# The late mixers of a two-block network: norms earlier among the fillers, decay levels reordered, head squares on ScalarE

## The chip, the cores and the metric

The kernel runs on one core of a Trainium2 chip. The core has five engines that work side by side: TensorE (PE, matrix products into PSUM), VectorE (DVE), ScalarE (ACT), GpSimd (POOL) and SyncE (SP, which here issues loads). The metric is the device time of one execution in microseconds (us); less is better.

## What is computed

The reference passes 256 tokens of width 1024 through two blocks of two layers each. Every layer is a mixer, a layer norm, a feed-forward part and a layer norm. The second block is the one that matters here: in both of its layers the mixer joins a gated linear attention (GLA, four heads) with a spatial gating unit (SGU), and the feed-forward part is a retrieval of experts ("PEER").

```python
def _mixer(x, w_in, w_gate_up, b_gate, gla_norm_g, sgu_ln_g, sgu_ln_b, sgu_w, sgu_b, w_out):
    h = x @ w_in
    q, k, v, r, a, su, sv = jnp.split(h, splits, axis=-1)
    logg = jax.nn.log_sigmoid((a @ w_gate_up + b_gate).astype(jnp.float32)) / GLA_GATE_NORMALIZER
    ...
    o = _gla_chunked(q, k, v, logg.reshape(B, S, GLA_HEADS, GLA_DK))
    o = _rms_norm(o, gla_norm_g).reshape(B, S, GLA_WIDTH) * jax.nn.silu(r)
    g = _spatial_gating(su, sv, sgu_ln_g, sgu_ln_b, sgu_w, sgu_b)
    return jnp.concatenate([o, g], axis=-1) @ w_out
```

GLA is o_t = q_t S_t with a state S that decays per channel. `_spatial_gating` normalizes gelu(sv) over its 512 channels (a row norm), mixes positions, and multiplies with gelu(su).

## The kernel before

Every weight matrix comes from HBM in tiles of 128x1024. SyncE loads them in one fixed order into a ring of three raw buffers. ScalarE copies each half tile (128x512) into a rounded high part (a "split", line 518), and GpSimd or VectorE subtracts it from the raw values to get the low part (line 545); in the mixers GpSimd does all of them. TensorE multiplies high by high, high by low and low by high (line 604). The halves live in a ring of five, so a split waits until TensorE has used the half five places before, and a raw buffer is loaded again when GpSimd has done the second subtraction of its tile. ScalarE and VectorE call `fed(n)` at written places of their programs; it advances a tile count and does all splits that this count allows. `split_next(n)` does at most n splits under the present count. Each engine runs its own program strictly in order, and semaphores join them.

`MixerS` (line 2322) is the mixer of the second block, run for layer 0 and layer 1. Its four methods `pe`, `act`, `dve` and `pool` are the programs of the engines. After the projections of q, k and the gate comes a loop that all engines walk in the same way (`steps(8, 3, len(FILLERS))`, line 181). The decay of the linear attention is built in eight levels, one for each entry of SIZES (line 2319): level j compares positions whose blocks of SIZES[j] tokens are neighbours. For a level, VectorE makes exponents from the cumulated gates (`dve_decays`, line 2615), ScalarE takes their Exp, VectorE multiplies q and k with them (`dve_factors`, line 2623), TensorE forms the products of the level (`pe_pairs`, line 2458), and VectorE copies these under a mask into the attention weights AA (`dve_weights`, line 2636). In turn i of the loop the engines do the decays of level i, the factors of level i-1 and the products and weights of level i-2, and then some of the fillers. These are pieces of other work, handed out evenly over the ten turns: FILLERS (line 2325) lists the projections su, sv, v and r (two k-tiles of 128 each, line 604 on TensorE, one `fed` on ScalarE and VectorE), the row norms of sv for the two halves of the tokens ("norm", `dve_norm`, line 2649, with its Sqrt on ScalarE between the variance and the reciprocal), and the two gates ("gate", `dve_gate`, line 2662). "norm" is nothing on TensorE.

After the loop come two more r steps, the transposes of the gated half of y (`take_quarter_act` and `take_quarter_dve` write their high and low parts hH and hL), the attention output "s.o" (PSUM, one bank for each half of the tokens), and the product with w_out. It runs over its eight k-tiles in the order OUT_LAST = 4, 5, 6, 7, 0, 1, 2, 3: the first four need only the gated half, and ahead of k=0 the attention half of y is normalized by head, multiplied with silu(r) and transposed. Of this, ScalarE does silu(r), the splits and the square root, and VectorE the rest:

```python
            dve.cp(self.y[:, t, 0:512], o, ("drained", ("s.o", n, t)))
            dve.tt(self.sq, o, self.y[:, t, 0:512], ALU.mult, ("drained", ("s.o", n, t)))
            dve.rsum(rms[:, t, 0:4], self.v3(self.sq))
            dve.ts(rms[:, t, 4:8], rms[:, t, 0:4], 1.0 / 128.0, EPS, ALU.mult, ALU.add, ("s.rv", n, t))
```

In the profile the tensors of the mixer lie in "arena", PSUM banks are "ps", and VectorE's helpers give lines 95 (product of two tensors), 100, 105 (product of three) and 111 to 144; ScalarE's give 159 and, with an accumulator, 161.

Of the kernel before, what the change touches and what calls it, by code (L numbers as in the profile page):

```python
# [10 lines left out]
U32 = mybir.dt.uint32  # L11
ALU = mybir.AluOpType
ACT = mybir.ActivationFunctionType
# [26 lines left out]
def bc(ap, pos, n):  # L40
    dims = [list(x) for x in ap.ap]
    dims.insert(pos, [0, n])
    return bass.AP(ap.tensor, ap.offset, dims)
# [728 lines left out]
def take_quarter_dve(dve, S, t, k0, *name, aside=False):  # L772
    b = S.bank[(*name, t, k0)]
    hi, lo = (S.aside[:, 0], S.aside[:, 1]) if aside else (S.hH[:, k0:k0 + 4], S.hL[:, k0:k0 + 4])
    dve.wait_ge(S.acted, *name, "hH", t, k0)
    dve.tt(lo[:, :, 128 * t:128 * t + 128], b.rearrange("p (k t) -> p k t", k=4),
           hi[:, :, 128 * t:128 * t + 128].bitcast(F32), ALU.subtract,
           (*name, "hL", t, k0), ("drained", (*name, t, k0)))
# [1537 lines left out]
        pool.fed(2 + len(MOE_TILES))  # L2316


SIZES = (128, 64, 32, 16, 8, 4, 2, 1)


class MixerS:


    FILLERS = [("su", i) for i in range(1, 4)] + [("sv", i) for i in range(4)] + [("v", i) for i in range(3)] + \
        [("norm", 0), ("v", 3), ("norm", 1), ("r", 0), ("gate", 0), ("r", 1), ("gate", 1)]

    def __init__(self, S, layer):
        self.S, self.layer = S, layer
        R = Room(S.arena, 10240)  # L2330
        self.aux = S.aux_views(S_AUX)
        self.qT = R.get(2, 256)
        self.kT = R.get(2, 256)
        self.QF = [R.get(2, 256) for _ in range(2)]
        self.KF = [R.get(2, 256) for _ in range(2)]
        self.bT = R.get(2, 256)
        self.aT = R.get(256)
        self.lev = R.get(8, 128)
        self.lg = R.get(2, 256)
        self.lt = R.get(2, 256)  # L2340
        self.vv = R.get(2, 512)
        self.rr = R.get(2, 512)
        self.su = R.get(2, 512)
        self.sv = R.get(2, 512)
        self.AA = R.get(3, 512)
        self.tq = [R.get(256) for _ in range(2)]
        self.tk = [R.get(256) for _ in range(2)]
        self.sq = R.get(512)
        self.y = R.get(2, 1024)
        self.rms = R.get(2, 16)  # L2350
        self.wa = S.nw[:, 0:256].rearrange("p (k a f) -> p k a f", k=8, a=2)
        self.swT = self.aux["swT"].rearrange("p (g t) -> p g t", g=4)
        self.norm_in = 4 if layer == 0 else 6
        self.norm_out = 5 + 2 * layer

    def pe(self, pe):
# [21 lines left out]
        for c in range(2):  # L2378
# [4 lines left out]
                   ("s.b", n, c))  # L2383
        for k, j in steps(8, 3, len(self.FILLERS)):
            if k == 2:
# [7 lines left out]
            elif k == "fill":  # L2393
                what, i = self.FILLERS[j]
                if what == "su":
# [74 lines left out]
    def act(self, act):  # L2470
        S, n = self.S, self.layer
        act.load(f"lev{n}", self.lev.rearrange("p l t -> p (l t)"), S.dram["lev"])
        act.log_exp()
        self.act_qk(act, 0)
        if n == 0:
            self.act_qk(act, 1)
        act.wait_ge(S.product, "s.a", n)
        act.cp(self.aT[0:32, :], S.bank["s.a", n][0:32, 0:256], ("s.aT", n), ("drained", ("s.a", n)))
        if n == 1:
            self.act_qk(act, 1)  # L2480
        for i in (2, 3):
            self.act_qk(act, i)
        act.wait_ge(S.vdone, "s.lt", n)
        act.act(self.lt, self.lt, ACT.Exp, scale=-1.0)
        act.act(self.lt, self.lt, ACT.Ln, ("s.lt", n), bias=1.0)
        act.fed()
        for k, j in steps(8, 3, len(self.FILLERS)):
            if k == 0:
                act.wait_ge(S.vdone, "s.t", n, j)
                act.act(self.tq[j % 2], self.tq[j % 2], ACT.Exp)  # L2490
                act.act(self.tk[j % 2], self.tk[j % 2], ACT.Exp, ("s.t", n, j))
            elif k == "fill":
                what, i = self.FILLERS[j]
                if what in ("su", "sv", "v", "r"):
                    act.fed()
                if (what, i) == ("sv", 2):
                    act.wait_ge(S.product, "s.su", n)
                    for t in range(2):
                        act.act(self.su[:, t, :], S.accs[2 * t], ACT.Gelu, ("s.su", n, t))
                elif (what, i) == ("v", 0):  # L2500
                    act.wait_ge(S.product, "s.sv", n)
                    for t in range(2):
                        act.act(self.sv[:, t, :], S.accs[2 * t + 1], ACT.Gelu, ("s.sv", n, t))
                elif (what, i) == ("r", 0):
                    act.wait_ge(S.product, "s.v", n)
                    for t in range(2):
                        act.cp(self.vv[:, t, :], S.accs[2 * t], ("s.v", n, t))
                elif what == "norm":
                    act.wait_ge(S.vdone, "s.nv", n, i)
                    st = S.st[:, 32 * i:32 * i + 32]  # L2510
                    act.act(st[:, 3:4], st[:, 2:3], ACT.Sqrt, ("s.nv", n, i))
        act.act(S.warm, S.eps, ACT.Silu)
        act.fed(2)
        act.wait_ge(S.product, "s.r", n)
        for t in range(2):
            act.act(self.rr[:, t, :], S.accs[2 * t + 1], ACT.Silu, ("s.r", n, t))
        for t in range(2):
            take_quarter_act(act, S, t, 4, "s.yT", n)
        act.act(S.warm, S.eps, ACT.Sqrt)
        act.fed()  # L2520
        for t in range(2):
            act.wait_ge(S.vdone, "s.rv", n, t)
            act.act(self.rms[:, t, 8:12], self.rms[:, t, 4:8], ACT.Sqrt, ("s.rv", n, t))
        act.fed(3)
        for t in range(2):
            take_quarter_act(act, S, t, 0, "s.yT", n)
        act.fed(2)
# [11 lines left out]
    def dve(self, dve):  # L2539
        S, n = self.S, self.layer  # L2540
# [25 lines left out]
        for c in range(2):  # L2566
            dve.wait_ge(S.product, "s.b", n, c)
            dve.cp(self.bT[:, c, :], S.bank["s.b", n, c][:, 0:256], ("drained", ("s.b", n, c)))
        for k, j in steps(8, 3, len(self.FILLERS)):
            if k == 0:  # L2570
# [5 lines left out]
            else:  # L2576
                what, i = self.FILLERS[j]
# [6 lines left out]
        S.vdone.at["s.AA", n] = S.vdone.at["s.w", n, 7]  # L2584
        dve.fed(2)
        for t in range(2):
            dve.wait_ge(S.acted, "s.r", n, t)
            dve.tt(self.v3(self.rr[:, t, :]), self.v3(self.rr[:, t, :]), bc(aux["glag"], 1, 4), ALU.mult)
        for t in range(2):
            take_quarter_dve(dve, S, t, 4, "s.yT", n)  # L2590
        for t in range(2):
            o, rms = S.bank["s.o", n, t], self.rms
            dve.wait_ge(S.product, "s.o", n, t)
            dve.cp(self.y[:, t, 0:512], o, ("drained", ("s.o", n, t)))
            dve.tt(self.sq, o, self.y[:, t, 0:512], ALU.mult, ("drained", ("s.o", n, t)))
            dve.rsum(rms[:, t, 0:4], self.v3(self.sq))
            dve.ts(rms[:, t, 4:8], rms[:, t, 0:4], 1.0 / 128.0, EPS, ALU.mult, ALU.add, ("s.rv", n, t))
        dve.fed(4)
        for t in range(2):
            yy, rms = self.y[:, t, 0:512], self.rms  # L2600
            dve.wait_ge(S.acted, "s.rv", n, t)
            dve.rcp(rms[:, t, 12:16], rms[:, t, 8:12])
            dve.tt(self.v3(yy), self.v3(yy), bc(rms[:, t, 12:16], 2, 128), ALU.mult)
            dve.tt(yy, yy, self.rr[:, t, :], ALU.mult, ("s.y", n, t))
        for t in range(2):
            take_quarter_dve(dve, S, t, 0, "s.yT", n)
        dve.fed(4)
# [7 lines left out]
    def dve_decays(self, dve, j):  # L2615
        S, n, size = self.S, self.layer, SIZES[j]
        tq, tk = self.tq[j % 2], self.tk[j % 2]
# [5 lines left out]
    def dve_factors(self, dve, j):  # L2623
        S, n, size = self.S, self.layer, SIZES[j]
        tqv = self.tq[j % 2].rearrange("p (n j) -> p n j", j=size)
# [10 lines left out]
    def dve_weights(self, dve, j):  # L2636

        S, n = self.S, self.layer
        if j == 0:
            dve.wait_ge(S.product, "s.p", n, 0, 0)  # L2640
            dve.cp(self.AA[:, 2, :], S.bank["s.p", n, 0, 0], ("s.w", n, j), ("drained", ("s.p", n, 0, 0)))
            return
        mask = bc(self.lev[:, j - 1, :].bitcast(U32), 1, 4)
        for t in range(2):
            dve.wait_ge(S.product, "s.p", n, j, t)
            dve.where(self.v3(self.AA[:, t, :]), mask, self.v3(S.bank["s.p", n, j, t]), ("s.w", n, j),
                      ("drained", ("s.p", n, j, t)))
# [620 lines left out]
```

## Time and profile before

| | us |
|---|---|
| median of 3 runs | 3053.72 (3052.47 to 3058.9) |
| span of the profiled execution | 3052.3 |
| TensorE busy | 2927.8 (96%) |
| VectorE busy | 2215.8 (73%) |
| ScalarE busy | 1846.0 (60%) |
| GpSimd busy | 1113.1 (36%) |
| mean granted clock of TensorE | 0.974 |

The span is from the first to the last instruction of the one execution that was traced, and what lies around it is small: the median is 1.4 us longer. Busy shares are means over stages with different limits, so a stage is read by itself: which wait ends last there. The chain that ended last is followed back from the end of the program. The granted clock is a share of full speed.

### The profile page before, as it was taken

Reading aid. Unit: us, or ns where it says so; the run is one execution under the profiler, and the core shown is the slowest. Engines: PE = TensorE matmul, PEld = TensorE weight load, DVE = VectorE, ACT = ScalarE, POOL = GpSimd, SP = SyncE. Lnnn points to the kernel's source line nnn. Section 1 sums busy time; section 2 is a strip of 40 time slices with the busy share of each in tenths; the row PEclk is TensorE's granted clock in tenths of the full one; section 3 lists DMA queues with packets and bytes.
Section 4 is the critical chain, followed back from the end, with each engine's and each line's share of the span. In section 5 each row is a group of like instructions: output and inputs, shape, how many; then the busy total and the mean of one; then the engine's idle time right before and its main releaser. Section 6 shows DMA issues by size and latency. Waiting matters only on the chain.

```text
span 3052.3 us, 47543 instructions
## 1 busy us (share of the span) xinstructions
PE 2927.8 (96%) x17218; PEld 2563.9 (84%) x17218; DVE 2215.8 (73%) x4106; ACT 1846.0 (60%) x2949; POOL 1113.1 (36%) x945
## 2 busy tenths in 40 slices
PE   8989999897999998899999999998999999999998
PEld 8768888776788876699999988887789999988887
DVE  4569999435899976677677587776669677667777
ACT  5658888444688875555666555554555666555554
POOL 4520000341100004588877610002578877720010
PEclk9979999898899998999999999999999999999999
DMA  6359999541799973357666777775346666676776
GB/s 222 114 198 360 375 370 367 193 168 52 261 372 368 374 292 106 115 178 227 204 203 202 224 242 241 243 241 194 111 160 219 210 202 203 205 249 242 241 242 204
DMA packets 203993, 701.70 MB, mean 230 GB/s; under 512 B 23602, under 2 KB 24754, under 8 KB 203504
## 3 DMA queue, kind: packets, MB, share of 16 engines
q1 hardware_dynamic: 170640, 619.07, 59.4%
q10 hardware_dynamic: 21056, 40.07, 3.5%
q0 software_dynamic: 12064, 39.52, 3.3%
q8 instruction: 138, 2.26, 0.3%
q14 instruction: 95, 0.78, 0.1%
HBM read 659.77 MB, written 38.80 MB: 229 GB/s over the span
## 4 chain that ended last, share of the span: by engine, by line
PE 91%; DVE 5%; ACT 2%; DMA 1%; issue 1%; POOL 0%; ACTq 0%; DVEq 0%; SPq 0%
PE ps L604 90%; PE ps L615 2%; DVE hrow L105 1%; DVE arena L95 1%; DVE ps L105 0%; DVE hL L95 0%; ACT splitb L518 0%; DMA hrow<-in_x_rows 0%; ACT arena L159 0%; DVE arena L100 0%; ACT hH L159 0%; POOL splitb L545 0%; DVE arena L105 0%; DMA rawb<-in_s_out 0%; DMA rawb<-in_peer_u 0%
## 5 line engine op out<-in xcount | busy, mean ns | idle before, releaser
L518 ACT ACTIVATE splitb<-rawb 128x512 fp32r<-128x512 f32 (+1 forms) x1306 | 826.3, 638 | 761.9 <-PE ps L604 657.0
L545 POOL TENSOR_TENSOR splitb<-rawb,splitb 128x512 fp32r<-128x512 f32 x739 | 955.5, 1306 | 768.1 <-ACT splitb L518 756.8
L604 PE MATMUL ps<-hH,splitb 128*128 128x256 f32 x5248 | 993.1, 286 | 14.8 <-DVE hL L95 9.7
L604 PEld LDWEIGHTS ps<-hH,splitb 128*128 128x128 f32 x5248 | 841.9, 194 | 21.8 <-issue 9.5
L604 PE MATMUL ps<-splitb,hid 128*128 128x512 f32 x3444 | 788.8, 389 | 0.9 <-issue 0.9
L604 PEld LDWEIGHTS ps<-splitb,hid 128*128 128x128 f32 x3444 | 646.1, 188 | 136.7 <-ACT hid L159 1.7
L604 PE MATMUL ps<-hL,splitb 128*128 128x256 f32 x2624 | 747.3, 285 | 0.0
L545 DVE TENSOR_TENSOR splitb<-rawb,splitb 128x512 fp32r<-128x512 f32 (+1 forms) x567 | 394.0, 715 | 181.0 <-ACT splitb L518 179.9
L604 PEld LDWEIGHTS ps<-hL,splitb 128*128 128x128 f32 x2624 | 508.5, 194 | 0.4
L604 PE MATMUL ps<-experts_r 128*128 128x512 f32 (+2 forms) x1364 | 338.7, 398 | 15.3 <-ACT experts_r L159 9.0
L604 PEld LDWEIGHTS ps<-experts_r 128*128 128x128 f32 (+1 forms) x1364 | 256.7, 195 | 71.1 <-ACT experts_r L159 7.5
L3041 POOL DMA_DIRECT2D aux<-spill x128 | 69.1, 540 | 593.4 <-DVE hid L95 587.0
L95 DVE TENSOR_TENSOR arena<-ps,arena 128x256 f32<-128x256 f32 (+3 forms) x308 | 133.2, 432 | 207.3 <-ACT arena L159 163.0
L518 ACT ACTIVATE splitb<-experts 128x1024 fp32r<-128x1024 f32 (+1 forms) x214 | 205.3, 966 | 88.9 <-PE ps L604 88.8
L545 POOL TENSOR_TENSOR splitb<-experts,splitb 128x512 fp32r<-128x512 f32 (+1 forms) x49 | 67.8, 1398 | 514.9 <-ACT splitb L518 460.7
L545 DVE TENSOR_TENSOR experts_r<-experts,experts_r 128x1024 fp32r<-128x1024 f32 x164 | 199.1, 1223 | 24.6 <-ACT experts_r L518 19.9
L545 DVE TENSOR_TENSOR splitb<-experts,splitb 128x1024 fp32r<-128x1024 f32 x165 | 200.4, 1224 | 18.1 <-ACT splitb L518 15.0
L159 ACT ACTIVATE arena<-ps 128x256 f32<-128x256 f32 (+3 forms) x411 | 169.6, 413 | 67.2 <-ACT gb L159 30.6
L604 PE MATMUL ps<-splitb,experts_r 128*128 128x512 f32 x828 | 208.3, 396 | 0.2
L604 PE MATMUL ps<-splitb,hH 128*128 128x512 f32 x608 | 197.9, 407 | 7.6 <-DVE hL L95 6.3
L518 ACT ACTIVATE experts_r<-experts 128x1024 fp32r<-128x1024 f32 x168 | 176.8, 1059 | 43.8 <-PE ps L604 43.5
L604 PEld LDWEIGHTS ps<-splitb,experts_r 128*128 128x128 f32 x828 | 153.9, 188 | 36.6 <-POOL splitb L545 1.0
(171 smaller groups left out, 3183.8 us busy)
## 6 DMA issues: line engine op xcount, KB each, us to landing
rawb<-in_peer_u SPq DMA_DIRECT2D x256, 512.0 KB, 3.9
rawb<-in_peer_v SPq DMA_DIRECT2D x256, 512.0 KB, 4.3
experts<-in_moe_gu SPq DMA_DIRECT2D x228, 512.0 KB, 5.4
experts<-in_moe_d SPq DMA_DIRECT2D x108, 512.0 KB, 5.3
rawb<-in_moe_gu SPq DMA_DIRECT2D x92, 512.0 KB, 5.4
aux<-spill POOLq DMA_DIRECT2D x128, 256.0 KB, 4.5
spill<-gb ACTq DMA_DIRECT2D x120, 256.0 KB, 4.1
rawb<-in_moe_d SPq DMA_DIRECT2D x52, 512.0 KB, 5.4
```

What stands on the lines that cost most here:

```text
L95: self.eng.tensor_tensor(o, a, b, op).then_inc(self.done.sem, self.done.step(*names))
L105: self.eng.scalar_tensor_tensor(out=o, in0=a, scalar=s, in1=b, op0=op0, op1=op1, accum_out=accum).then_inc(self.done.sem, self.done.step(* ...
L159: self.eng.activation(o, a, f, bias=bias, scale=scale).then_inc(self.done.sem, self.done.step(*names))
L518: self.eng.activation(S.split(m)[0], S.raw(n)[:, off:off + w], ACT.Copy).then_inc(S.hi.sem, S.hi.step(("half", m)))
L545: self.eng.tensor_tensor(l, raw, h.bitcast(F32), ALU.subtract).then_inc(self.low.sem, self.low.step(("half", m), *([("raw", n)] if last el ...
L604: return self.eng.matmul(o, w, x, start=start, stop=stop)
L615: return self.eng.transpose(o, a, self.S.ident)
L3041: pool.eng.dma_start(self.hb[i % 3], S.spill.ap()[n, i, :, :]).then_inc(ring.sem, ring.step(("back", i)))
```

## The change

It touches `MixerS` and SIZES alone. The fillers come in another order: both row norms stand after the first and the second v step. The levels run with block sizes 128, 64, 32, 16, 1, 2, 4, 8, and the mask is found by the size. In the output stage VectorE takes hL of the gated half ahead of its two products with the norm gains. The squares of s.o are summed by head on ScalarE (eight activations with an accumulator), which reads s.o from PSUM, ahead of its next splits; and y is formed by VectorE directly from s.o in PSUM, head by head, with the reciprocal norm as scalar and silu(r) times gain as second tensor. The buffer sq goes.

```diff
-SIZES = (128, 64, 32, 16, 8, 4, 2, 1)
+SIZES = (128, 64, 32, 16, 1, 2, 4, 8)
...
-    FILLERS = [("su", i) for i in range(1, 4)] + [("sv", i) for i in range(4)] + [("v", i) for i in range(3)] + \
-        [("norm", 0), ("v", 3), ("norm", 1), ("r", 0), ("gate", 0), ("r", 1), ("gate", 1)]
+    FILLERS = [("su", i) for i in range(1, 4)] + [("sv", i) for i in range(4)] + \
+        [("v", 0), ("norm", 0), ("v", 1), ("norm", 1), ("v", 2), ("v", 3),
+         ("r", 0), ("gate", 0), ("r", 1), ("gate", 1)]
...
         act.act(S.warm, S.eps, ACT.Sqrt)
+        for t in range(2):
+            act.wait_ge(S.product, "s.o", n, t)
+            for h in range(4):
+                act.eng.activation(self.y[:, t, 128 * h:128 * h + 128], S.bank["s.o", n, t][:, 128 * h:128 * h + 128],
+                                   ACT.Square, accum_out=self.rms[:, t, h:h + 1]).then_inc(
+                    act.done.sem, act.done.step(("s.ss", n, t)))
+            act.split_next(1)
         act.fed()
...
         for t in range(2):
+            take_quarter_dve(dve, S, t, 4, "s.yT", n)
+        for t in range(2):
             dve.wait_ge(S.acted, "s.r", n, t)
             dve.tt(self.v3(self.rr[:, t, :]), self.v3(self.rr[:, t, :]), bc(aux["glag"], 1, 4), ALU.mult)
         for t in range(2):
-            take_quarter_dve(dve, S, t, 4, "s.yT", n)
-        for t in range(2):
-            o, rms = S.bank["s.o", n, t], self.rms
-            dve.wait_ge(S.product, "s.o", n, t)
-            dve.cp(self.y[:, t, 0:512], o, ("drained", ("s.o", n, t)))
-            dve.tt(self.sq, o, self.y[:, t, 0:512], ALU.mult, ("drained", ("s.o", n, t)))
-            dve.rsum(rms[:, t, 0:4], self.v3(self.sq))
+            rms = self.rms
+            dve.wait_ge(S.acted, "s.ss", n, t)
             dve.ts(rms[:, t, 4:8], rms[:, t, 0:4], 1.0 / 128.0, EPS, ALU.mult, ALU.add, ("s.rv", n, t))
         dve.fed(4)
         for t in range(2):
-            yy, rms = self.y[:, t, 0:512], self.rms
+            o, rms = S.bank["s.o", n, t], self.rms
             dve.wait_ge(S.acted, "s.rv", n, t)
             dve.rcp(rms[:, t, 12:16], rms[:, t, 8:12])
-            dve.tt(self.v3(yy), self.v3(yy), bc(rms[:, t, 12:16], 2, 128), ALU.mult)
-            dve.tt(yy, yy, self.rr[:, t, :], ALU.mult, ("s.y", n, t))
+            for h in range(4):
+                cols = slice(128 * h, 128 * h + 128)
+                dve.stt(self.y[:, t, cols], o[:, cols], rms[:, t, 12 + h:13 + h], self.rr[:, t, cols], ALU.mult,
+                        ALU.mult, ("s.y", n, t), ("drained", ("s.o", n, t)), own=h == 0)
...
-        mask = bc(self.lev[:, j - 1, :].bitcast(U32), 1, 4)
+        mask = bc(self.lev[:, 7 - SIZES[j].bit_length(), :].bitcast(U32), 1, 4)
```

## Rows read from the trace of the kernel before

**Rows 1.** The page: chain that ended last, by engine; GpSimd's largest group.
```profile
PE 91%; DVE 5%; ACT 2%; DMA 1%; issue 1%; POOL 0%; ACTq 0%; DVEq 0%; SPq 0%
...
L545 POOL TENSOR_TENSOR splitb<-rawb,splitb 128x512 fp32r<-128x512 f32 x739 | 955.5, 1306 | 768.1 <-ACT splitb L518 756.8
```
**Rows 2.** TensorE's waits, first mixer, 1205 to 1275: total us, times, longest.
```profile
PE ps L604 <- DVE arena L95: 3.4, 2, 2.0
PE ps L604 <- DVE hL L95: 1.6, 2, 0.8
```
**Rows 3.** Windows, both mixers: busy us (x instructions) of each engine, PEclk, DMA share, GB/s.
```profile
1241.30:1243.60 2.30, 2.11 (x16) 1.62 (x16) 1.94 (x5) 0.00 (x0) 0.00 (x0) 1.00 0.47 175
1244.20:1247.60 3.40, 3.40 (x10) 2.64 (x9) 1.84 (x4) 0.63 (x1) 0.81 (x1) 0.50 0.00 0
...
2179.40:2186.40 7.00, 6.87 (x23) 5.39 (x24) 6.16 (x13) 2.48 (x4) 3.24 (x3) 0.51 0.24 75
```
**Rows 4.** TensorE in time: start, us, instruction [idle before]; levels 3 to 7.
```profile
1217.03 2.30 PE L604 MATMUL ps<-arena 64*128 64x128 f32 x16
...
1224.93 3.95 PE L604 MATMUL ps<-arena 64*128 64x128 f32 x32
...
1233.28 1.49 PE L604 MATMUL ps<-arena 64*128 64x128 f32 x12 [1.44 <-DVE arena L95]
...
1241.38 2.31 PE L604 MATMUL ps<-arena 64*128 64x128 f32 x16 [1.96 <-DVE arena L95]
...
2178.67 3.31 PE L604 MATMUL ps<-arena 64*128 64x128 f32 x16 [1.45 <-DVE arena L95]
```
**Rows 5.** ScalarE in time, first mixer, around the Exp of level 5.
```profile
1220.44 1.28 ACT L159 ACT_TABLE_LOAD   x1
1221.74 0.87 ACT L159 ACTIVATE arena<-arena 128x256 f32<-128x256 f32 x2
1222.51 1.80 ACT L518 ACTIVATE splitb<-rawb 128x512 fp32r<-128x512 f32 x3
```
**Rows 6.** VectorE in time, first mixer: levels, the first row norm, a gate.
```profile
1207.09 1.62 DVE L95 TENSOR_TENSOR arena<-arena 128x256 f32<-128x256 f32 x4
...
1218.54 1.60 DVE L140 COPY_PREDICATED arena<-arena,ps 128x512 f32<-128x512 uint32 x2 [3.04 <-PE ps L604]
...
1228.07 0.69 DVE L136 BATCH_NORM_STATS2 st<-arena 128x6 f32<-128x512 f32 x1
...
1229.01 0.15 DVE L100 TENSOR_SCALAR st<-st 128x1 f32<-128x1 f32 x1
1229.44 0.17 DVE L128 RECIPROCAL st<-st 128x1 f32<-128x1 f32 x1 [0.27 <-ACT st L159]
...
1230.22 1.42 DVE L95 TENSOR_TENSOR arena<-arena,aux 128x512 f32<-128x512 f32 x2
1231.67 1.56 DVE L95 TENSOR_TENSOR arena<-arena 128x256 f32<-128x256 f32 x4
...
1249.15 1.51 DVE L105 SCALAR_TENSOR_TENSOR arena<-ps,aux,arena 128x128 f32<-128x128 f32 x4 [2.87 <-PE ps L604]
```
**Rows 7.** VectorE and GpSimd in time, the same stretch of the output stage.
```profile
1268.19 3.08 DVE L95 TENSOR_TENSOR arena<-arena 128x512 f32<-128x512 f32 x2
...
1267.29 3.43 POOL L545 TENSOR_TENSOR splitb<-rawb,splitb 128x512 fp32r<-128x512 f32 x2
```
**Rows 8.** ScalarE in time, first block: an Exp with accumulator, then two splits.
```profile
85.88 0.40 ACT L161 ACTIVATE arena<-arena 128x128 f32<-128x128 f32 x1
...
86.28 1.14 ACT L518 ACTIVATE splitb<-rawb 128x512 fp32r<-128x512 f32 x2
```
**Rows 9.** Output stage, first mixer: ScalarE in time, then two pieces of the chain.
```profile
1259.11 0.20 ACT L159 ACTIVATE st<-st 128x1 f32<-128x1 f32 x1
...
1267.36 3.41 DMA rawb<-in_s_out
...
1272.78 1.26 PE ps L604 x4
```

More of the change, by code:

```diff
@@ L2347, in __init__ @@
         self.tk = [R.get(256) for _ in range(2)]
-        self.sq = R.get(512)
         self.y = R.get(2, 1024)
```

## The prediction

> **What bounds the kernel now.** I read the page first: the chain that ended last runs 91% through TensorE [rows 1]. So only what makes TensorE wait, or run at half clock, moves the end. The change touches the two GLA/SGU mixers alone, some 120 us each, and I call them mixer 0 (its loop from 1197 to 1244) and mixer 1 (2142 to 2190). The second view is TensorE's waits inside them. Mixer 0: 3.4 us in two waits on VectorE's "arena" products (the level factors), and 1.6 us in two waits for hL in the output stage [rows 2]. Mixer 1 has one factor wait, 1.45 [rows 4]. The third view is the granted clock: half (1.2 GHz) for 3.4 us in mixer 0 and for about 7 us in mixer 1 (0.51), and full (2.4 GHz) before; each fall came within 3 us of the end of a factor wait [rows 3, 4]. In TensorE's order of time the waits are found again: the levels j=4 and j=5 run back to back (32 matmuls in 3.95 us), j=6 waits 1.44 and j=7 1.96, each after a row norm of VectorE [rows 4, 6].
>
> **The loop, part by part.** Write d, f, w for decays, factors and weights of a level. The two orders, from `steps` and FILLERS, differ from turn 5 on:
>
> before: d5 f4 w3 **v1 v2** | d6 f5 w4 **norm0** | d7 f6 w5 **v3 norm1** | f7 w6 r0 gate0 | w7 r1 gate1
> after: d5 f4 w3 **norm0 v1** | d6 f5 w4 **norm1** | d7 f6 w5 **v2 v3** | f7 w6 r0 gate0 | w7 r1 gate1
>
> TensorE does the products of a level at its w, and can only start level j when VectorE has done f(j). Before, f5 is ahead of norm0, and v1, v2 and level 4 cover it. After, norm0 stands ahead of f5, and TensorE has only v1 and level 4 between level 3 and level 5. So a wait appears at level 5. Its length, for mixer 0 on the old clock (mixer 1 has the same rows 945.4 us later):
> - ScalarE, unchanged up to here: Gelu of sv, table load at 1220.44, Exp of level 5 from 1221.74 to 1222.61 [rows 5]. Behind it now comes norm0's Sqrt, with a table load of 1.28 first (1222.68 to 1223.96): Sqrt is done at 1224.2.
> - VectorE: w3 ends at 1220.15. norm0's first half (statistics to the +eps) takes 1.1 us, 1228.07 to 1229.16 before [rows 6], and is done at 1221.3. VectorE then stands until 1224.2, with d6 and f5 queued behind it.
> - norm0's second half is a reciprocal, a scaling and two products of 128x512 (1.42): 2.2 us, 1229.44 to 1231.64, when GpSimd rests, as it did before [rows 6]. Now it will not rest: after the Sqrt, ScalarE goes on to v1's `fed` and makes two splits at 1224.1 and 1224.6 (three such took 1.80, [rows 5]), so GpSimd subtracts from 1224.8 to about 1228.0. Two SBUF products beside GpSimd's subtractions took 3.08, and two subtractions 3.43 [rows 7]. The ends are therefore 1226.6 (no contention) and 1228.5 (as in [rows 7]); I take the second, since both engines are then in the same pairing as there.
> - d6 and f5, four operations of 128x256, 1.56 in a row [rows 6]: f5 done at 1230.2, or 1228.2 without contention.
> - TensorE: level 3 at 1217.03 as before, v1 from 1219.26 (half of the 5.67 until 1224.93, [rows 4]) until 1222.1, level 4, and level 5 could start 1.65 later (32 matmuls 3.95, 16 alone 2.30): 1223.7. It starts at 1230.2: **a stall of 6.5 us**.
>
> What is late next? Level 6 needs f6: w4 1.6, norm1's first half 1.1, Sqrt, second half 2.2 (GpSimd idle, no split is released before v2), d7, f6 1.56: about 7 us after f5. Level 5 at half clock, v2 and v3 are 2.3 + 5.7 or more: covered, by about 1 us. Level 7 stands behind r0 and gate0: covered. So the old waits go. With the same origin (next start possible) they were 1.5 and 2.05 in mixer 0 and 1.5 in mixer 1. **Net of the stalls: +2.9 and +5.0 us.** ScalarE also gets one more table load (Exp of level 7 after norm1's Sqrt, 1.28): it stands beside v2 and v3 and costs nothing; if v2 were not already split, it would.
>
> The clock: after a 1.4 us wait mixer 1 ran its level and the row groups behind it at half clock for 7 us, some 3.4 lost; mixer 0 lost half of 3.4, 1.7 [rows 3]. In the new order TensorE does nothing for about 6 us and restarts with the same sparse level products as in mixer 1, whose level took 3.31 for 2.30 [rows 4]. I take 3.2 lost in each (bounds 1.7 from mixer 0 and 4.2, mixer 1's with one longer stretch). **Net: +1.5 and -0.2.**
>
> The Trainium skill speaks against the new order here ("ScalarE: Activation LUTs", section Table sets: the hidden batching unit): activations should be grouped by table set, all Exp and then all Sqrt, and its example counts about 2.7 us per load. The traced load is 1.28 [rows 5]. By the page's figure the stall would be 1.4 longer in each mixer, an estimate.
>
> **Decay order.** All levels work on 256 elements per operation whatever their size, and the mask index follows the size. Sizes 8 and 16 (d4, f3 at 1207.09) took 1.62 for four operations, sizes 1 and 2 (d7, f6 at 1231.67) 1.56 [rows 6]. Cost 0; what would show otherwise is a slower d or f at level 4.
>
> **The output stage.** Gain first: hL is now subtracted ahead of the two glag products, so it no longer waits for them, and row step k=4 starts right behind s.o: the 0.8 of [rows 2] goes. VectorE's copy, square, reduction and two products of SBUF go, and four products out of PSUM per half come; the gate's four of that shape took 1.51, with GpSimd at work [rows 6]. But the time of k=0 is not set by VectorE alone. ScalarE's chain before is: split of the second half of k=7, GpSimd's subtraction, the load of k=2 (3.41) into that buffer, split of k=2, and only then hH, hL, and TensorE at 1272.78, 2.0 behind the landing [rows 9]. After the change: table load and Sqrt end at 1259.31 as before [rows 9]; then eight squares with accumulator. The nearest row is a 128x128 Exp from SBUF with its accumulator read: 0.40 from one start to the next operation, 0.53 with a wait for its own result [rows 8]; PSUM sources of that size may be shorter, so 0.33 to 0.53, and I take 0.40: 1262.5. `split_next(1)` does nothing, since `fed` has already split all that this tile count allows. Then two splits (1.14, [rows 8]) and two Sqrt of 0.2 with their waits (0.5). GpSimd's three subtractions can start at 1263.2 and at 1.3 each [rows 1] end at 1267.1; the load lands at 1270.5, and TensorE starts at 1272.5. So **-0.3 per mixer**, between -1.0 (0.33) and +0.7 (0.53): squares on ScalarE give back what VectorE wins, because they stand ahead of the splits. Removed cover: TensorE reaches the second half of k=6 at 1265.2 (five halves of 1.42, [rows 4], behind k=4's start at 1258.1); its subtraction ends at 1264.5, so a square of 0.53 would begin to make the rows wait.
>
> **Sum.** 2.9 + 5.0 + 1.5 - 0.2 - 0.6 = +8.6 us on the profiled 3052.3, so 3060.9; the median of the runs is 1.4 above the profile, so 3062.3, and I say 3062.
>
> **Rivals.**
> 1. No contention in norm0 (GpSimd's splits come too late or VectorE keeps ahead): f5 2.0 earlier, twice: +4.6, 3058. For it: VectorE's scaling starts before GpSimd's first subtraction. Against: two products of 0.7 cannot end before it.
> 2. The clock falls inside the long wait and is back soon after: 1.7 lost per mixer as in mixer 0 [rows 3], 3.0 less in sum: 3059. Against: sparse level products come first.
> 3. The other side: norm0 is early enough. If its Sqrt did not stand behind Gelu, Exp and two loads on ScalarE, the second half would run from 1221.5, f5 would be done at 1225.1, and level 5 would wait 1.4, with no fall of the clock. It decides at a Sqrt before about 1222. Then 1.4 for 3.5 and 1.5, the clock's 1.7 and 3.4 back, and the tail: -8, 3046. The two loads and the Exp are in the trace in that order [rows 5], which speaks against it.
> 4. Squares at 0.53 or more: tail +0.7 twice instead of -0.3, 3064.
> 5. The page's load: +2.8, 3065; all loads in these rows are 1.28.
>
> **How the numbers follow.** Forecast 0.48, rivals 0.16, 0.14, 0.09, 0.11 (squares), 0.02. A measurement of this kernel tells 0.2% (6.1 us) from no change, so slower begins at 3059.8 and faster ends at 3047.6. The forecast's own spread (stall and clock, 2 us) puts 0.41 of its 0.48 to slower; rivals 1 and 2 straddle the bound (0.03 and 0.05 slower), 4 and 5 are slower: 0.62. Same: 0.07 + 0.13 + 0.09 = 0.29. Faster: rival 3, 0.09. The range runs from below rivals 1 and 2 (3055) to the forecast with the upper clock bound (+2) and the slow tail (+2): 3066.5.
>
> **What would show it.** TensorE's waits in each mixer: one wait of about 6 us on VectorE's arena products, in front of level 5, with Sqrt on ScalarE and two stretched products of norm0 before it, none at levels 6 and 7; the granted clock half behind it; k=4 right behind s.o; TensorE at k=0 still behind the load of k=2; eight squares of about 0.4 between the Sqrt table load and the splits. Wrong would be: f5 done ahead of norm0's end, a wait at 6 or 7 that stays, or a full clock behind the wait.

## The result: 0.2% slower, and where it went

The changed kernel takes 3059.3 us (median of 20 runs, 3052.88 to 3065.2), the kernel before 3052.85 in its 20 runs beside it: 6.45 us more, a ratio of 1.0020 with an interval of 1.0014 to 1.0027. The forecast was 3062, the range 3055 to 3066.5. The profiled execution has a span of 3058.2 against 3052.3.

I cut each mixer into three stretches by TensorE's order of time. The "loop" runs from the start of level 3 to the transposes of the gated half of y, the "output" from there to the first matmul of k=0, the "rows" from there to the last product with w_out. The stretch ahead of mixer 0, whose code is the same everywhere, differs by several us from one execution to the next (the first level product of mixer 0 starts between 1178.9 and 1191.0 us in these profiles), so stretches are compared, and whole times only with their intervals. Every stretch is from the one profiled execution of its kernel.

| us, mixer 0 / mixer 1 | before | after | difference | forecast |
|---|---|---|---|---|
| loop | 37.38 / 36.81 | 41.32 / 41.92 | +3.94 / +5.11 | +4.4 / +4.8 |
| output | 18.37 / 18.45 | 16.95 / 16.91 | -1.42 / -1.54 | -0.3 / -0.3 |
| rows | 10.67 / 10.66 | 10.67 / 10.67 | 0 | 0 |

The four differences sum to 6.09; all else between the two spans is -0.2.

The page of the changed kernel still gives nearly the whole chain that ended last to TensorE (by engine, as in [rows 1]):

```profile
PE 90%; DVE 4%; ACT 2%; DMA 2%; POOL 1%; issue 1%; ACTq 0%; DVEq 0%; SPq 0%
```

TensorE's waits of the changed kernel in mixer 0 (total us, times, longest), first 1205 to 1250, then 1250 to 1278, stand against [rows 2]: one long wait in the place of two short ones, and in the output stage one wait for hL in the place of two.

```profile
PE ps L604 <- DVE arena L95: 5.4, 1, 5.4
...
PE ps L604 <- DVE hL L95: 1.3, 1, 1.3
```

TensorE in time (start, us, instruction, in brackets the idle time before and its releaser) shows levels 4 to 7, to be set beside [rows 4] (the x12 of 1.49 there is level 6 cut by the view's end; whole, it is 16 in 2.30). The last line is level 5 of mixer 1.

```profile
1222.18 2.30 PE L604 MATMUL ps<-arena 64*128 64x128 f32 x16
1229.92 3.83 PE L604 MATMUL ps<-arena 64*128 64x128 f32 x16 [5.43 <-DVE arena L95]
...
1240.80 2.30 PE L604 MATMUL ps<-arena 64*128 64x128 f32 x16
...
1246.87 2.30 PE L604 MATMUL ps<-arena 64*128 64x128 f32 x16
...
2177.53 3.83 PE L604 MATMUL ps<-arena 64*128 64x128 f32 x16 [5.43 <-DVE arena L95]
```

Level 5 waits 5.43 in both mixers and then takes 3.83 for the 2.30 of the others; levels 6 and 7 no longer wait. Why it waits is read from ScalarE and then VectorE and GpSimd in time, in the same stretch (as [rows 5, 6]):

```profile
1220.42 1.28 ACT L159 ACT_TABLE_LOAD   x1
1221.71 0.87 ACT L159 ACTIVATE arena<-arena 128x256 f32<-128x256 f32 x2
1222.66 1.28 ACT L159 ACT_TABLE_LOAD   x1
1223.95 0.20 ACT L159 ACTIVATE st<-st 128x1 f32<-128x1 f32 x1
1224.06 1.13 ACT L518 ACTIVATE splitb<-rawb 128x512 fp32r<-128x512 f32 x2
```

```profile
1221.18 0.15 DVE L100 TENSOR_SCALAR st<-st 128x1 f32<-128x1 f32 x1
1224.19 0.16 DVE L128 RECIPROCAL st<-st 128x1 f32<-128x1 f32 x1 [2.86 <-ACT st L159]
1224.39 0.55 DVE L100 TENSOR_SCALAR arena<-arena,st 128x512 f32<-128x512 f32 x1
1224.97 3.30 DVE L95 TENSOR_TENSOR arena<-arena,aux 128x512 f32<-128x512 f32 x2
1228.31 1.56 DVE L95 TENSOR_TENSOR arena<-arena 128x256 f32<-128x256 f32 x4
...
1224.75 2.98 POOL L545 TENSOR_TENSOR splitb<-rawb,splitb 128x512 fp32r<-128x512 f32 x2 [4.40 <-ACT splitb L518]
```

VectorE has norm0's variance at 1221.3 and stands 2.86 us until the Sqrt that ScalarE does behind a load, the Exp of level 5 and another load. Its two products then take 3.30 instead of 1.42, beside GpSimd's subtractions (e5 below takes these away), and only at 1228.31 come d6 and f5, for which level 5 waits.

The granted clock by windows (columns as in [rows 3]), mixer 0's low stretch and the one behind it, then mixer 1's low stretch:

```profile
1226.60:1236.84 10.24, 6.75 (x24) 5.27 (x25) 9.28 (x19) 4.46 (x8) 1.12 (x1) 0.50 0.15 51
1236.84:1258.30 21.46, 21.14 (x114) 17.06 (x113) 8.03 (x16) 9.39 (x15) 13.46 (x11) 1.00 0.32 106
...
2175.50:2185.74 10.24, 8.05 (x27) 6.27 (x28) 9.21 (x20) 4.96 (x8) 0.72 (x1) 0.50 0.08 32
```

It falls inside the wait and stays at half (1.2 GHz) for 10.24 us; 6.9 of it lie behind level 5's start in mixer 0 and 8.2 in mixer 1.

The output stage, as the chain that ended last gives it (start, us, what), stands against [rows 9]:

```profile
1261.72 1.28 ACT L159
...
1263.02 0.20 ACT st L159
1263.22 1.80 ACT arena L2523 x14
...
1265.29 0.53 ACT splitb L518
...
1265.89 3.81 POOL splitb L545 x3
...
1269.72 3.56 DMA rawb<-in_s_out
...
1275.28 1.74 PE ps L604 x6
```

This is the chain that the prediction named, link by link (hH and hL, left out here, stand between the landing and TensorE). L2523 is the squares.

### The profile page after: what moved, and what is told of

Read it like the earlier page. It is cut to its first block, busy times and chain, and to the rows that moved or that the text cites. A ratio compares the mean times of both kernels' runs of the same rounds, so it can differ in the third digit from the quotient of the medians.

```text
span 3058.2 us, 47571 instructions
## 1 busy us (share of the span) xinstructions
PE 2929.0 (96%) x17218; PEld 2567.4 (84%) x17218; DVE 2200.5 (72%) x4102; ACT 1854.5 (61%) x2983; POOL 1111.0 (36%) x945
## 4 chain that ended last, share of the span: by engine, by line
PE 90%; DVE 4%; ACT 2%; DMA 2%; POOL 1%; issue 1%; ACTq 0%; DVEq 0%; SPq 0%
PE ps L604 88%; PE ps L615 2%; POOL splitb L545 1%; DMA rawb<-in_peer_u 1%; DVE hrow L105 1%; ACT splitb L518 1%; DVE arena L95 1%; DVE ps L105 0%; DMA rawb<-in_s_T 0%; ACT arena L159 0%; ACT L159 0%; DVE hL L95 0%; ACT hH L159 0%; DMA hrow<-in_x_rows 0%; DVE experts_r L95 0%
## 5 line engine op out<-in xcount | busy, mean ns | idle before, releaser
L604 PE MATMUL ps<-hH,splitb 128*128 128x256 f32 x5248 | 996.7, 286 | 14.9 <-DVE hL L95 9.8
L604 PEld LDWEIGHTS ps<-hH,splitb 128*128 128x128 f32 x5248 | 844.7, 194 | 22.3 <-issue 10.2
L95 DVE TENSOR_TENSOR arena<-ps,arena 128x256 f32<-128x256 f32 (+5 forms) x304 | 130.8, 430 | 204.6 <-ACT arena L159 162.4
```

The source lines that it names most:

```text
L95: self.eng.tensor_tensor(o, a, b, op).then_inc(self.done.sem, self.done.step(*names))
L604: return self.eng.matmul(o, w, x, start=start, stop=stop)
```

## The experiments

All are built on the changed kernel, except the two that say so. A ratio is against the kernel before on the same chip.

**The filler order back, the rest of the change kept (e1).**

```diff
-    FILLERS = [("su", i) for i in range(1, 4)] + [("sv", i) for i in range(4)] + \
-        [("v", 0), ("norm", 0), ("v", 1), ("norm", 1), ("v", 2), ("v", 3),
-         ("r", 0), ("gate", 0), ("r", 1), ("gate", 1)]
+    FILLERS = [("su", i) for i in range(1, 4)] + [("sv", i) for i in range(4)] + [("v", i) for i in range(3)] + \
+        [("norm", 0), ("v", 3), ("norm", 1), ("r", 0), ("gate", 0), ("r", 1), ("gate", 1)]
```

> The changed kernel with the fillers of before; level order, hL ahead, squares on ScalarE and output from PSUM stay. Two stretches of each mixer are compared: the loop (level 3 on TensorE to the transposes of the gated half: 37.4 and 36.8 us before, 41.3 and 41.9 after) and the output stage (those transposes to k=0: 18.4 before, 16.9 after). If the filler order alone makes the loss, the loop goes back to 37.4 and 36.8, the output stage stays at 16.9, and the kernel is 2.9 us faster than before. If the level order or the squares take part, the loop stays above 38.5 in each mixer.

Measured: 3050.17 us, ratio 0.9994 (0.9985 to 1.0003). Loops 37.39 / 35.36, with the old waits of 3.4 in two and 1.4 in one; output 16.91 / 16.93. So the loss of the loop is the filler order's. The levels run in the new order here, and mixer 0's loop is that of before within 0.01: the order of the sizes costs nothing. By the whole time the 2.9 us expected can't be told from no gain. Mixer 1 is 1.45 shorter because its low clock lasted 3.4 us in this execution and 6.8 in that of before.

**The filler order alone, in the kernel before (e2).** The diff is that of the change's FILLERS.

> The kernel before with the new fillers alone. If the filler order makes the loss: loop 41.3 and 41.9, one wait of 5.4 us at level 5 in each mixer, output stage 18.4, and 9.0 us slower than before. If parts of the change only act together: loop under 40, less than 5 us slower.

Measured: 3061.97 us, ratio 1.0044 (1.0030 to 1.0059). One wait of 5.4 in each mixer, loops 41.32 / 41.78, output 18.33 / 18.45. The loops' sum is 8.91 over before, nearly the 9.05 of the change, and the output stage gains nothing. The whole time is no sharper measure here: the four executions reach from 3055.97 to 3069.61, and the profiled one is the fastest of them (its first level product starts 6.0 us earlier than before).

**Two causes inside the wait, one at a time.** In e6 ScalarE does norm0's Sqrt ahead of the Exp of level 5; in e5 it makes v1's splits one turn later, so that GpSimd rests while VectorE does norm0's products. `act_root` is the wait and the Sqrt that stood in the branch of "norm".

```diff
             if k == 0:
+                if j == 5:
+                    self.act_root(act, 0)
                 act.wait_ge(S.vdone, "s.t", n, j)
...
-                elif what == "norm":
-                    act.wait_ge(S.vdone, "s.nv", n, i)
-                    st = S.st[:, 32 * i:32 * i + 32]
-                    act.act(st[:, 3:4], st[:, 2:3], ACT.Sqrt, ("s.nv", n, i))
+                elif (what, i) == ("norm", 1):
+                    self.act_root(act, i)
```

> The changed kernel, but ScalarE takes the Sqrt of norm0 ahead of the Exp of level 5 instead of behind it (one table load fewer, and GpSimd's next subtractions still start behind both). If the wait at level 5 hangs on Sqrt standing behind Gelu, Exp and two loads, the Sqrt comes at about 1221.8 instead of 1223.95 in mixer 0, its two products end before GpSimd starts, level 5 waits 2 to 3.3 us instead of 5.4, the loop falls to 37 to 39, and the kernel is 4 to 8 us faster than the changed one. If norm0's place alone makes the wait, it stays above 4.5 and the loop above 40.

```diff
-                if what in ("su", "sv", "v", "r"):
+                if what in ("su", "sv", "v", "r") and (what, i) != ("v", 1):
                     act.fed()
+                elif (what, i) == ("norm", 1):
+                    act.fed()
...
-                elif what == "norm":
+                if what == "norm":
```

> The changed kernel, but ScalarE does the two splits of v1 behind the Exp of level 6 instead of right behind norm0's Sqrt, so GpSimd rests during norm0's two products. If these were stretched by GpSimd's subtractions, they take 0.7 each instead of 1.6, and the wait at level 5 is 3.5 instead of 5.4. As in e6_root_first the clock may take much of it back: loop 39.5 to 40.5, 2 to 4 us faster than the changed kernel. If the stretch has another cause, the products stay at 1.6 and nothing moves.

Measured for e6: 3054.72 us, ratio 1.0011 (1.0002 to 1.0020); the wait is 3.3, but the loops are 40.37 / 39.91, not below 39 as expected. For e5: 3055.86 us, ratio 1.0016 (1.0006 to 1.0025); the wait is 3.5 as expected, the loops 39.79 / 39.41. VectorE in time, e6 first, then e5, then TensorE's level 5 in e6, then the clock of e6 by windows (0.8 us before level 5 starts, and behind it):

```profile
1218.19 0.16 DVE L128 RECIPROCAL st<-st 128x1 f32<-128x1 f32 x1 [0.63 <-ACT st L159]
...
1218.97 1.42 DVE L95 TENSOR_TENSOR arena<-arena,aux 128x512 f32<-128x512 f32 x2
1220.42 3.57 DVE L95 TENSOR_TENSOR arena<-arena 128x256 f32<-128x256 f32 x4
```

```profile
1222.94 0.17 DVE L128 RECIPROCAL st<-st 128x1 f32<-128x1 f32 x1 [2.86 <-ACT st L159]
...
1223.72 1.42 DVE L95 TENSOR_TENSOR arena<-arena,aux 128x512 f32<-128x512 f32 x2
1225.17 1.56 DVE L95 TENSOR_TENSOR arena<-arena 128x256 f32<-128x256 f32 x4
```

```profile
1224.05 3.83 PE L604 MATMUL ps<-arena 64*128 64x128 f32 x16 [3.32 <-DVE arena L95]
```

```profile
1223.20:1224.00 0.80, 0.00 (x0) 0.00 (x0) 0.79 (x1) 0.29 (x1) 0.51 (x1) 0.52 0.84 189
1224.05:1233.40 9.35, 9.19 (x29) 7.21 (x30) 8.35 (x17) 2.85 (x6) 1.28 (x1) 0.50 0.10 39
```

Each removes the cause it was made for. With the Sqrt early VectorE stands 0.63 instead of 2.86, a gain of 2.2, and the splits now fall on d6 and f5, which take 3.57 for 1.56. With the splits late the products are back at 1.42, which is the 1.9 that the contention cost. e5 moves ScalarE's splits and GpSimd's subtractions together, but in the changed kernel the splits end at 1225.19, 0.2 behind the start of the products, and the subtractions at 1227.73: it is these that lie beside the products. But e6 shows that the length of the wait is not the price: the clock is low for 10.2 us all the same, falls only 0.85 before level 5 starts, and so 9.4 of it lie on work, where the changed kernel had 6.9. In mixer 0 the wait is 2.1 shorter and the loop only 0.95. In mixer 1, where 8.4 us of low clock lie on work against 8.2, the loop gains 2.0, nearly the whole. Where the fall lies thus differs from mixer to mixer, and I don't know what sets it. The whole times don't reach what was expected: against the changed kernel's 1.0020, e6 is 2.7 us faster by the ratios (the loops give 3.0; 4 to 8 expected) and e5 1.2 (the loops give 4.0; 2 to 4 expected). The intervals hold the loops' figures in both.

**TensorE kept busy through the wait (e4).** Twenty throwaway matmuls of 128x512 stand between the levels 4 and 5.

```diff
+                elif (what, i) == ("norm", 1):
+                    pe.wait_ge(S.acted, "s.sv", n, 1)
+                    for _ in range(20):
+                        pe.mm(S.accs[1], S.hH[:, 0, 0:128], S.hH[:, 0:2, :].rearrange("p k t -> p (k t)"), True, True)
```

> The changed kernel with 20 products of 128x512 put between level 4 and level 5 on TensorE, written to a PSUM bank that nobody reads any more: work that adds nothing to the output. They take about 4.5 of the 5.4 us in which TensorE waited. If the half clock behind level 5 comes from TensorE's standing still, the clock stays full, level 5 takes 2.3 us instead of 3.8, the loop falls by 3.4 and 4.3 us to about 38 in both mixers, and the kernel is 7 us faster than the changed one though it does more. If the half clock is owed to something else (the level products themselves, say), the loop stays at 41.

Measured: 3055.15 us, ratio 1.0008 (0.9996 to 1.0021), loops 38.41 / 38.39. TensorE in time and the clock by windows (level 4 to 5, level 5 to 6):

```profile
1228.25 2.30 PE L604 MATMUL ps<-arena 64*128 64x128 f32 x16
1230.48 4.83 PE L604 MATMUL ps<-hH 128*128 128x512 f32 x20
1236.04 2.30 PE L604 MATMUL ps<-arena 64*128 64x128 f32 x16 [0.73 <-DVE arena L95]
```

```profile
1228.20:1236.00 7.80, 6.95 (x37) 5.24 (x36) 5.57 (x8) 4.97 (x8) 3.04 (x2) 1.00 0.21 69
1236.00:1243.90 7.90, 7.70 (x40) 5.99 (x40) 6.95 (x15) 4.64 (x8) 0.34 (x1) 1.00 0.00 0
```

Level 5 starts 7.79 after level 4, where it was 7.74: the stall is the same. But the clock stays full, level 5 takes its 2.30, and the loops are 2.9 and 3.5 shorter. So the clock's share of the loss is 2.9 and 3.5, and it comes from TensorE standing still, not from the level products behind it. By the ratios the kernel is 3.7 us faster than the changed one, not the 7 expected; the loops' 6.4 lie within the interval.

**The norms where there is cover (e7).** The old order, with r0 and norm1 exchanged, so that TensorE has r0 as well between the levels 5 and 6.

```diff
-    FILLERS = [("su", i) for i in range(1, 4)] + [("sv", i) for i in range(4)] + \
-        [("v", 0), ("norm", 0), ("v", 1), ("norm", 1), ("v", 2), ("v", 3),
-         ("r", 0), ("gate", 0), ("r", 1), ("gate", 1)]
+    FILLERS = [("su", i) for i in range(1, 4)] + [("sv", i) for i in range(4)] + [("v", i) for i in range(3)] + \
+        [("norm", 0), ("v", 3), ("r", 0), ("norm", 1), ("gate", 0), ("r", 1), ("gate", 1)]
```

> The changed kernel with another filler order: v0 v1 v2, norm0, v3, r0, norm1, gate0, r1, gate1. Against the order of before, r0 and norm1 change places, so two projections stand behind norm0 and no level is left behind norm1 but the last. If a norm costs nothing where about 7 us of TensorE work stand between it and the next level, no level waits more than 0.5, the clock stays full, a wait of up to 2 us may come ahead of gate1, the loop takes 32 to 35, and the kernel is 7 to 12 us faster than before. If norms cost their length wherever they stand, the loop stays above 37.

Measured: 3039.72 us, ratio 0.9968 (0.9958 to 0.9977), the fastest of all: 12.6 us under before by the medians, 9.8 (7.0 to 12.8) by the ratio. Eight of the ten executions took 3037.22 to 3042.78, the other two 3046.36 and 3050.37. TensorE in time (levels 4 and 5 together, 6, gate 0, 7) and the two loops by windows:

```profile
1223.42 3.95 PE L604 MATMUL ps<-arena 64*128 64x128 f32 x32
...
1232.98 2.30 PE L604 MATMUL ps<-arena 64*128 64x128 f32 x16
1235.21 1.16 PE L604 MATMUL ps<-arena,aux 128*128 128x128 f32 x8
1236.30 2.30 PE L604 MATMUL ps<-arena 64*128 64x128 f32 x16
```

```profile
1195.00:1247.70 52.70, 51.48 (x282) 40.07 (x282) 33.86 (x60) 33.31 (x53) 32.44 (x26) 1.00 0.40 124
2133.00:2186.00 53.00, 51.77 (x284) 40.30 (x283) 34.52 (x61) 33.30 (x53) 33.57 (x26) 1.00 0.39 123
```

No level waits, the clock is full, and the loops are 32.25 in both mixers. The loops' gain of 5.13 and 4.56 and the output stage's of 1.46 and 1.56 (16.91 / 16.89) sum to 12.7, the gain by the medians and the upper end of the interval. Beside e1, which differs by the one exchange alone, the loops are 5.14 and 3.11 shorter and the median is 10.4 lower.

**hL ahead of the gain products alone, in the kernel before (e8).**

```diff
         for t in range(2):
+            take_quarter_dve(dve, S, t, 4, "s.yT", n)
+        for t in range(2):
             dve.wait_ge(S.acted, "s.r", n, t)
             dve.tt(self.v3(self.rr[:, t, :]), self.v3(self.rr[:, t, :]), bc(aux["glag"], 1, 4), ALU.mult)
-        for t in range(2):
-            take_quarter_dve(dve, S, t, 4, "s.yT", n)
```

> The kernel before with hL of the gated half taken ahead of the two products with the gains, alone. Theory: the wait of 0.8 between s.o and k=4 goes, but k=0 hangs on ScalarE's split of k=7, GpSimd's subtraction and the load of k=2, so the output stage stays at 18.4 (at most 0.2 less) and the time is that of before. Rival: the 0.8 is gained at the end too, output stage 17.6, 1.6 us faster.

Measured: 3057.16 us, ratio 1.0019 (1.0010 to 1.0029); the output stage is 0.49 and 0.35 longer, not equal and not shorter. VectorE and the chain in e8:

```profile
1260.23 1.49 DVE L95 TENSOR_TENSOR hL<-ps,hH 128x512 fp32r<-128x512 f32 x2 [6.50 <-ACT hH L159]
1261.75 1.42 DVE L95 TENSOR_TENSOR arena<-arena,aux 128x512 f32<-128x512 f32 x2
...
1268.57 0.17 DVE L100 TENSOR_SCALAR arena<-arena 128x4 f32<-128x4 f32 x1
```

```profile
1268.89 0.62 ACT splitb L518
...
1269.58 1.33 POOL splitb L545
1270.93 3.42 DMA rawb<-in_s_out
```

In the kernel before, the gain products filled the time in which VectorE waits for hH. Now they start 4.25 us behind the origin of the stage instead of 1.41, behind hL, and so does VectorE's whole sum of squares, on which the second Sqrt, the splits behind it and the load of k=2 hang (the last step of the sum starts 11.07 behind the origin, 10.60 before; k=0 18.86, 18.37 before). hL's own wait is gone and k=0 comes later all the same. In mixer 0 the wait of 2.06 in front of the last transposes also let the clock fall for 3.4 us on the rows, which took 12.26. Mixer 1's loop is 1.48 shorter, as in e1, where its low clock was short as well. Loops, outputs and rows come to +1.0, less than the 5.8 of the whole time; 3.1 of the longer span of this profile lie ahead of mixer 0, in code that is the same, so the rest is not explained by the edit.

**Each square done twice (e9).**

```diff
+                act.eng.activation((self.tq, self.tk)[t][h // 2][:, h % 2 * 128:h % 2 * 128 + 128],
+                                   S.bank["s.o", n, t][:, 128 * h:128 * h + 128],
+                                   ACT.Square, accum_out=self.rms[:, t, 12 + h:13 + h]).then_inc(
+                    act.done.sem, act.done.step(("s.ss", n, t)))
```

> The changed kernel with every square done twice (the second into scratch columns): 16 activations of 0.25 instead of 8 ahead of the splits, 2.0 us more on ScalarE in each output stage. Theory: the start of k=0 hangs on the chain squares, splits, three subtractions, load, split, hH, so the output stage grows by 1.7 to 2.0 us, 16.9 to 18.7 or more, and the kernel is 3.5 to 4 us slower than the changed one. Rival: TensorE's rows and transposes end last anyway, output stage 16.9 to 17.3.

Measured: 3063.64 us, ratio 1.0043 (1.0026 to 1.0060). The output stage is 18.95 / 18.91, 2.0 longer in each mixer: eight squares of 0.25 each, none of it hidden, so the squares do stand on the path of k=0. The wait for hL grows from 1.3 to 2.9, and behind it the clock is at half for 3.4 us, so the rows take 12.25 / 12.23 instead of 10.67. That part I had not expected. TensorE's wait in mixer 0's output stage:

```profile
PE ps L604 <- DVE hL L95: 2.9, 1, 2.9
```

## Why the prediction came out right, and where its sum was off

**The stall at level 5: right, with its cause.** With e7 as the zero (no waits, full clock, loop 32.25), both loops can be split. A stall is the time from level 4's start to level 5's less the 1.65 that two levels back to back need; what level 5 to level 6 takes over the 7.91 and 7.89 of e4 (10.88 and 11.47) is the clock; for before the clock is what the old waits leave of the loop's excess over 32.25.

| us, mixer 0 / 1 | before | after | net | forecast |
|---|---|---|---|---|
| stalls | 3.55 / 1.5 | 6.1 / 6.1 | +2.5 / +4.6 | +2.9 / +5.0 |
| clock | 1.6 / 3.1 | 3.0 / 3.6 | +1.4 / +0.5 | +1.5 / -0.2 |

The stall came out 0.4 shorter than 6.5: f5 ended at 1229.86, forecast 1230.2, and level 4 started 0.1 later. In the sum this miss is partly made up by luck: over both mixers the stalls came out 0.8 below the forecast and the clock 0.6 above it. Rival 1 (no contention) is out by the 3.30, and e5 prices it at 1.9. Rival 3 needed the Sqrt ahead of the Exp; in the changed kernel it stands behind it, as [rows 5] said, and e6, which makes that rival's condition true, shows that even then the splits hit d6 and f5 and the wait is 3.3, not 1.4: its price was wrong as well.

**What is late next: nothing, right.** Levels 6 and 7 don't wait; ScalarE's added table load lies beside v2 and v3.

**The clock: right in size (3.0 and 3.6 for the 3.2 forecast), in part by luck.** I took about the 7 us at half clock of mixer 1 before, behind the restart. Half lasted 10.24, but 3.3 and 2.0 of it lay in the wait, where it costs nothing. Rival 2 was right that the clock falls inside the wait and wrong that it is back soon after. What neither had is that a shorter wait can so give part of its gain back (e6, mixer 0).

**The loads.** All table loads around the wait are 1.28 us, and behind the two in front of the Exp and the Sqrt the activation starts 0.01 after its load. The Trainium skill ("ScalarE: Activation LUTs", section Table sets: the hidden batching unit) wants activations grouped by table set and counts about 2.7 us per load; the measurement decides against the figure, and rival 5 with it. On its advice about the order the rows give a count only: ScalarE loads tables 7 times in mixer 0's loop after the change, 6 times before and 6 times in e7; no run does all Exp ahead of all Sqrt.

**Decay order: 0, right** (e1). **`split_next`: nothing, right**; no further split stands between the squares and `fed`'s two.

**The tail: right mechanism, wrong size.** The forecast was -0.3 per mixer, measured -1.42 and -1.54, below my bound of -1.0. From the origin of the stage (the transposes of the gated half) the links stand so: end of the first Sqrt 4.90 forecast and 4.89 measured, end of the squares 8.1 and 6.96, end of the third subtraction 12.7 and 11.4, the load landed 16.1 and 14.9, k=0 18.1 and 16.95. All of the miss enters in one link: a square took 0.25 where I put 0.40, and 0.33 was my lower bound, so eight are 1.14 shorter than I said. The row I took was an Exp from SBUF that stood alone [rows 8]; the squares read PSUM, and eight in a row without waits overlap each with the next. The trace of before had a nearer row: without an accumulator, ScalarE's 128x128 from PSUM take 0.28 and those from SBUF 0.35. How much of the miss is the source and how much the overlap, no run separates. Rival 4 (0.53 or more) is out. This term, -2.96 in place of -0.6, is most of the way from 3062 to 3059.3 (2.4 us); the rest is about the 0.9 by which the kernel before took less in its 20 runs than in the three that I added to. Of the parts of the tail, e8 prices hL alone and e9 shows the squares on the path; what y straight from PSUM gives by itself no run shows, but it is not in the chain above.

**hL.** I counted the gain of moving hL as real in the row steps and as not decisive for k=0. e8 shows that alone it costs 0.4 per mixer, because the squares stand behind it on VectorE. In the changed kernel ScalarE has them; whether the move pays there no run shows.

**The chances.** I had put 0.62 on slower, from 3059.8 on; 3059.3 lies just short of that bound, on the side to which I gave 0.29. That the kernel is slower is shown by the interval (1.0014 to 1.0027), that it is so by more than 0.2% is not.

## What to carry to other kernels

A row norm is a round trip between two engines, and everything behind it in the queue of the first waits for its whole length, 8 us here. Place it by counting what TensorE still has to do before the next product that stands behind it, not by how early its input is ready; one exchange of two fillers by that count (e7 beside e1) took 8.3 us out of the two loops, where the early place added 9. And do not price a wait by its length alone: see where the low clock behind it falls, because on work it can take back half of the wait saved, as in mixer 0 of e6.

## What the runs showed of the hardware that I had not expected

- Squares of 128x128 with accumulator, from PSUM, back to back on ScalarE, start every 0.25 us, although an ACTIVATE is shown with 0.26 and the read of its accumulator with 0.19 behind it (ScalarE in time; then VectorE, for the next point):

```profile
1263.13 0.26 ACT L2523 ACTIVATE arena<-ps 128x128 f32<-128x128 f32 x1
1263.29 0.19 ACT L2523 ACTIVATION_READ_ACCUMULATOR arena<-ps 128x1 f32 x1
1263.38 0.27 ACT L2523 ACTIVATE arena<-ps 128x128 f32<-128x128 f32 x1
```

```profile
1266.67 1.13 DVE L105 SCALAR_TENSOR_TENSOR arena<-ps,arena 128x128 f32<-128x128 f32 x4
```

- VectorE's new products out of PSUM, the second fence above: four of 128x128 in 1.13, where the gate's four of the same shape took 1.51 in [rows 6]. Of the new four only the first waits for an own result; that this is the reason no run shows.
- A wait of 1.3 in the output stage left the clock full, one of 2.9 there (e9) did not, and one of 1.45 ahead of level 6 of mixer 1 before did not either, while one of 1.44 ahead of the same product in mixer 0 left it full [rows 3, 4]. The length of a wait alone did not tell whether the clock falls.
